# Two ordinary tiles instead of four at the head of each feed-forward stage, and paced bias transfers

**Profile.** The page is one execution under the profiler, slowest core; times in us unless marked ns, Lnnn a source line. Parts: engine busy times, 40 slices in busy tenths (PEclk is TensorE's granted clock), DMA queues, the critical chain, the costliest instruction groups (busy, mean ns, idle before and its releaser), DMA issues.

```text
span 2085.6 us, 34512 instructions
## 1 busy us (share of the span) xinstructions
PE 2036.5 (98%) x13775; PEld 1775.9 (85%) x13775; DVE 1558.3 (75%) x2293; ACT 1017.7 (49%) x1597; POOL 537.0 (26%) x431
## 2 busy tenths in 40 slices
PE   7999999999999999999999999999699999999998
PEld 6899998788888887999998899999565678999997
DVE  7777776595777898777776877776479857877775
ACT  5444444453445455444445544444267755544444
POOL 0334330001000002333420333342217412334330
PEclk9999999999999999999999999999899999999999
DMA  5333334332253423333323333334910112333332
GB/s 154 93 110 102 97 105 106 91 93 72 61 142 92 91 82 92 111 92 110 104 85 98 105 108 92 111 102 87 156 42 20 42 56 86 102 112 92 102 91 71
DMA packets 325284, 196.06 MB, mean 94 GB/s; under 512 B 14891, under 2 KB 317110, under 8 KB 325126
## 3 DMA queue, kind: packets, MB, share of 16 engines
q1 hardware_dynamic: 322502, 184.21, 30.5%
q0 software_dynamic: 2624, 9.67, 3.2%
HBM read 191.07 MB, written 2.79 MB: 93 GB/s over the span
## 4 chain that ended last, share of the span: by engine, by line
PE 63%; DVE 5%; DMA 2%; issue 2%; POOL 2%; ACT 1%; DVEq 0%; ACTq 0%; POOLq 0%
PE ps L1993 9%; PE ps L1995 9%; PE ps L1994 9%; PE ps L2058 4%; PE ps L2057 4%; PE ps L2059 4%; PE ps L1872 3%; PE ps L1871 3%; PE ps L1873 3%; DMA w_raw<-in_ffn_w_down 2%; PE ps L2565 1%; PE ps L2536 1%; POOL index_scores L541 1%; PE ps L2515 1%; PE ps L2078 1%
## 5 line engine op out<-in xcount | busy, mean ns | idle before, releaser
L1027 DVE TENSOR_TENSOR w_lo<-w_raw,w_hi 128x1024 fp32r<-128x1024 f32 (+1 forms) x351 | 425.7, 1213 | 72.3 <-ACT w_hi L563 72.2
L563 ACT ACTIVATE w_hi<-w_raw 128x1024 fp32r<-128x1024 f32 (+1 forms) x351 | 361.6, 1033 | 229.3 <-PE ps L1873 110.0
L472 POOL TENSOR_TENSOR sq<-w_raw 128x512 f32<-128x512 f32 x72 | 96.6, 1342 | 953.0 <-DMA w_raw<-in_ffn_w_up 923.5
L1995 PE MATMUL ps<-h_hi,w_lo 128*128 128x256 f32 x864 | 244.5, 283 | 0.0
L1993 PE MATMUL ps<-h_hi,w_hi 128*128 128x256 f32 x864 | 244.2, 283 | 0.0
L2057 PE MATMUL ps<-act_hi,w_hi 128*128 128x512 f32 x512 | 200.0, 391 | 0.0
L2058 PE MATMUL ps<-act_lo,w_hi 128*128 128x512 f32 x512 | 200.0, 391 | 0.0
L2059 PE MATMUL ps<-act_hi,w_lo 128*128 128x512 f32 x512 | 199.2, 389 | 0.0
L1993 PE MATMUL ps<-s_hi,mix_hi 128*128 128x256 f32 x576 | 164.4, 285 | 10.9 <-issue 8.2
L1993 PEld LDWEIGHTS ps<-h_hi,w_hi 128*128 128x128 f32 x864 | 165.6, 192 | 2.7
L1995 PEld LDWEIGHTS ps<-h_hi,w_lo 128*128 128x128 f32 x864 | 165.6, 192 | 0.0
(11 more groups left out here) (409 smaller groups left out, 5367.3 us busy)
## 6 DMA issues: line engine op xcount, KB each, us to landing
w_raw<-in_ffn_w_gate SPq DMA_DIRECT2D x88, 512.0 KB, 3.8
w_raw<-in_ffn_w_up SPq DMA_DIRECT2D x88, 512.0 KB, 3.8
w_raw<-in_ffn_w_down SPq DMA_DIRECT2D x64, 512.0 KB, 3.4
w_raw<-in_hy_w_in SPq DMA_DIRECT2D x44, 512.0 KB, 3.8
w_raw<-in_ffn_w_down SPq DMA_DIRECT2D x32, 384.0 KB, 3.5
w_raw<-in_hy_w_out SPq DMA_DIRECT2D x16, 512.0 KB, 3.9
acum_rows<-acum_scratch POOLq DMA_DIRECT2D x4, 1024.0 KB, 10.5
bias_rows<-line_scratch POOLq DMA_DIRECT2D x8, 512.0 KB, 24.0
```

Source lines behind the costliest of these rows:

```text
L563: act.activation(w_hi[:, s, 0:width[n]], w_raw[:, s, 0:width[n]], ACT.Copy).then_inc(hi_ready, 1)
L1027: dve.tensor_tensor(w_lo[:, s, 0:width[n]], w_raw[:, s, 0:width[n]], w_hi[:, s, 0:width[n]].bitcast(F32), ALU.subtract).then_inc(lo_ready, 1)
L1995: mm = pe.matmul(dst, wl, rh[:, k, :], start=False, stop=k == 3, skip_group_check=True)
```

**Old kernel.**

| what | value |
|---|---|
| median time of 3 runs | 2090.96 us (2090.89 to 2091.29) |
| profiled execution, its own time | 2087.45 us |
| its span | 2085.6 us |
| PE (TensorE) busy | 2036.5 us, 98% |
| DVE (VectorE) busy | 1558.3 us, 75% |
| ACT (ScalarE) busy | 1017.7 us, 49% |
| POOL (GpSimd) busy | 537.0 us, 26% |
| DVE L1027, one `w_lo` of 128x1024 | 1213 ns mean |
| DVE L1165, one `mix_lo` of 128x1536 | 1752 ns mean |
| DVE L1187, one product of 128x512 | 1468 ns mean |
| DVE L1173, one scaling of a gate (ffn2) | 684 ns |
| POOL L472, one of the four weight sums | 1342 ns mean |
| ACT L646, one `mix_hi` of 128x1536 | 1488 ns mean |
| a transfer of `bias_rows`, 512 KB | 24.0 us median to landing |
| GpSimd's DMA queue from 1400 to 1540 us | 4.72 MB, 26.0% of the 16 DMA engines' time |
| causal additions to `bias_rows` on POOL (L529) | from 1491.66 us, 13.08 us |
| first score addition on POOL (L536) | 1558.59 us |

**Computes.**

```python
def swiglu(h, wg, wu, wd):
    return (jax.nn.silu(h @ wg) * (h @ wu)) @ wd
...
    # SEQ = 512 tokens, D_MODEL = 1024, D_FF = 2816, DEPTH = 2
    for layer in range(DEPTH):
        h = rmsnorm(x, ffn_norm_g[layer, 0])
        x = x + 0.5 * swiglu(h, ffn_w_gate[layer, 0], ffn_w_up[layer, 0], ffn_w_down[layer, 0])
        h = rmsnorm(x, mix_norm_g[layer])
        ...
        # layer 0: x = x + gla_ssd_mixer(h, ...), layer 1: x = x + dsa_mixer(h, ..., rel_bias)
        h = rmsnorm(x, ffn_norm_g[layer, 1])
        x = x + 0.5 * swiglu(h, ffn_w_gate[layer, 1], ffn_w_up[layer, 1], ffn_w_down[layer, 1])
    return rmsnorm(x, final_norm_g)
```

**Change tried.**

- PLAIN goes from 4 to 2, so tiles 2 and 3 of each of the four feed-forward stages become block products; no down pack follows them. The order of the small steps on ScalarE and VectorE at the head of a stage is adapted, in ffn0 in another way than in the others.
- ScalarE copies the first partial product (`keep(f, 0)`) of some tiles earlier: ahead of `act_high` in the tiles that don't follow a tile with a down pack. In tiles 2 and 3, `keep(f, 1)` no longer has a third weight unit ahead of it.
- GpSimd issues the `bias_rows` transfers one at a time, each after one more unit has been used: the first when two down units of ffn2 are left, the last when five units of mix1 are used. The transfer of `w_uv_sb` follows; `causal_neg` is made ahead of them all.

```diff
@@ -60,7 +60,7 @@
 UC = KT * P
 HC = UC // 2
 PHASES = ((0, 4), (4, 4), (8, 4), (12, 4), (16, 6))
-PLAIN = 4
+PLAIN = 2
 BB, BA, BC = 0, 2, 6
 STAGES = ["ffn0", "mix0", "ffn1", "ffn2", "mix1", "ffn3"]
 
@@ -515,14 +515,15 @@
             if "mix1" in STAGES:
                 pool.wait_ge(prod_done, 5 * (FFNS.index("ffn2") + 1) * (FT - PLAIN))
 
-                for j, p0 in enumerate(range(0, P, SKEW)):
-                    lines = bass.AP(tensor=line_dram.tensor, offset=P - 1 - p0, ap=[[LINE - 1, SKEW], [SKEW * LINE, AH], [1, TOK]])
-                    pool.dma_start(bias_rows[p0:p0 + SKEW, :, :], lines).then_inc(pool_landed, 16)
-                pool.dma_start(w_uv_sb[:, :, :], a["dsa_w_uv"][0].rearrange("h c d -> c h d")).then_inc(pool_landed, 16)
                 pool.memset(causal_neg[:, :], 0.0).then_inc(a_cneg, 1)
                 pool.wait_ge(a_cneg, 1)
                 pool.affine_select(out=causal_neg[:, :], in_=causal_neg[:, :], compare_op=ALU.is_ge, fill=MASKED,
                                    base=0, pattern=[[-1, P]], channel_multiplier=1).then_inc(a_cneg, 1)
+                for j, p0 in enumerate(range(0, P, SKEW)):
+                    pool.wait_ge(unit_used, UB["mix1"] - 2 + j)
+                    lines = bass.AP(tensor=line_dram.tensor, offset=P - 1 - p0, ap=[[LINE - 1, SKEW], [SKEW * LINE, AH], [1, TOK]])
+                    pool.dma_start(bias_rows[p0:p0 + SKEW, :, :], lines).then_inc(pool_landed, 16)
+                pool.dma_start(w_uv_sb[:, :, :], a["dsa_w_uv"][0].rearrange("h c d -> c h d")).then_inc(pool_landed, 16)
                 pool.wait_ge(a_cneg, 2)
                 pool.wait_ge(pool_landed, BIAS_IN)
                 for h in range(AH):
@@ -645,25 +646,24 @@
                         act.wait_ge(prod_done, 5 * (k - 1))
                     act.activation(mix_hi[:, f % 2, :], mix_raw, ACT.Copy).then_inc(t_hi_ready, 1)
                 act.wait_ge(x_upd, XB[st])
+                if st == STAGES[0]:
+                    rms_out(st)
+                    produce_hi(n + 4)
                 for k in range(KT):
                     act.activation(s_raw[:, k, :], x[:, k, :], ACT.Copy, scale=gains[:, GAIN[st] + k:GAIN[st] + k + 1]).then_inc(s_hi_ready, 1)
-                produce_hi(n + 4)
-                rms_out(st)
+                if st == STAGES[0]:
+                    silu(0)
+                else:
+                    produce_hi(n + 4)
+                    rms_out(st)
                 s_high(0)
                 s_high(1)
-                silu(0)
+                if st != STAGES[0]:
+                    silu(0)
                 produce_hi(n + 5)
                 s_high(2)
                 act_high(0)
-                produce_hi(n + 6)
-                silu(1)
-                produce_hi(n + 7)
-                act_high(1)
                 t_high(PLAIN)
-                produce_hi(n + 8)
-                silu(2)
-                produce_hi(n + 9)
-                act_high(2)
                 if st == STAGES[0]:
                     line_out()
                 for f in range(PLAIN, FT):
@@ -672,15 +672,19 @@
                         silu(f - 1)
                     else:
                         silu_half(f - 1, 1)
+                    produce_hi(nxt_unit)
                     if f == PLAIN:
+                        keep(f, 0)
                         s_high(3)
-                    produce_hi(nxt_unit)
+                    elif f <= 4 or f - 1 == LAST + 4:
+                        keep(f, 0)
                     act_high(f - 1)
                     if f < FT - 1:
                         t_high(f + 1)
-                    keep(f, 0)
+                    if 4 <= f - 1 < LAST + 4:
+                        keep(f, 0)
                     produce_hi(nxt_unit + 1)
-                    if f >= LAST + 4:
+                    if not 4 <= f < LAST + 4:
                         keep(f, 1)
                         silu_half(f, 0)
                     else:
@@ -1222,26 +1226,22 @@
                     xt = x[:, d % KT:d % KT + 1, :]
                     dve.scalar_tensor_tensor(out=xt, in0=ps[:, 4 + j:5 + j, :], scalar=0.5, in1=xt,
                                              op0=ALU.mult, op1=ALU.add).then_inc(x_upd, 1)
-                h_sums()
-                produce_lo(n + 4)
+                if st == STAGES[0]:
+                    scaled(0)
+                    produce_lo(n + 4)
+                    h_sums()
+                else:
+                    h_sums()
+                    produce_lo(n + 4)
                 s_low(0)
-                scaled(0)
+                if st != STAGES[0]:
+                    scaled(0)
                 s_low(1)
                 product(0)
                 produce_lo(n + 5)
                 s_low(2)
                 act_low(0)
-                produce_lo(n + 6)
-                scaled(1)
-                product(1)
-                produce_lo(n + 7)
-                act_low(1)
                 t_low(PLAIN)
-                produce_lo(n + 8)
-                scaled(2)
-                product(2)
-                produce_lo(n + 9)
-                act_low(2)
                 for f in range(PLAIN, FT):
                     nxt_unit = gate_unit(st, f) + 2
                     added = 4 <= f - 1 < LAST + 4
@@ -1262,7 +1262,7 @@
                     produce_lo(nxt_unit + 1)
                     if f < FT - 1:
                         t_low(f + 1)
-                    if f < LAST + 4:
+                    if 4 <= f < LAST + 4:
                         produce_lo(nxt_unit + 2)
                     up_sums(f)
                 n = gate_unit(st, FT - 1) + 2
@@ -2090,17 +2090,12 @@
                 unit(n + 3, 3, h_hi, h_lo, KT)
                 if st == STAGES[0]:
                     pe.wait_ge(x_upd, KT)
-                for f in (2, 3):
-                    pe.wait_ge(gate_scaled, gb + f)
-                    unit(n + 2 * f, 2 * (f % 2), h_hi, h_lo, KT)
-                    pe.wait_ge(up_scaled, fb + f - 1)
-                    unit(n + 2 * f + 1, 2 * (f % 2) + 1, h_hi, h_lo, KT)
                 if st == STAGES[0]:
                     pe.wait_ge(rb_ready, 1)
                     bias_line_and_params()
                 for f in range(PLAIN, FT):
                     seven(f)
-                    if f < LAST + 4:
+                    if 4 <= f < LAST + 4:
                         down_pack(f)
                 n = gate_unit(st, FT - 1) + 2
                 for m in range(2):
```

**Estimate beforehand.** The prediction took TensorE to bound the kernel nearly everywhere, busy in 98% of the span. It summed 15.6 + 5 - 3 + 3 = about 20 us off 2091, so 2071 us, range 2062 to 2081 us.

**Outcome.** Change in run time: +1.4%.

The changed kernel takes 2121.17 us (median of 4 runs, 2118.33 to 2122.68) against 2091.02 us before: a ratio of 1.0142, with a 95% interval from 1.0125 to 1.016. It is 30 us slower, where 20 us faster were forecast. The profiled execution took 2118.33 us.

The account below looks back on a forecast made before the run.

Parts of the forecast that it names:

- the 6.5 us of the forecast: Feed-forward stages: eight tiles become block products, 10.1 us each instead of 10.9, saving 8 x 0.8 = 6.5 us.
- the price of the stage heads: Heads of the four feed-forward stages: 0.5 to 1 us of new waiting each, leaving 3 us of the 6.5.
- Its strongest case against itself: Paced transfers starve mix1's first units (15 us), VectorE 3 us late per head: about 2096 us; slower by over 0.2%: 0.03.
- 15.6 + 5 - 3 = 17.6 of the sum: Pacing: 15.6 us wait in ffn2's down units removed, 5 us of clock regained, 3 us given back in mix1.
- the 3: mix1: weights come later beside the paced bias transfers, giving back 3 us.
- forecast for 1535: GpSimd: bias whole at about 1520 us, its additions done by 1535, before GpSimd's scores need the engine.

**Why the prediction was wrong.**

**The main cause.** The kernel got 30 us slower because two ordinary tiles are too short to cover what the other engines must do before the first block products. This costs 54 us, and the paced transfers give back 24: with the pacing alone the kernel took 2067.0 us, with the whole change 2121.2 us, before 2091.0 us. In the changed kernel TensorE waits 30.1 us, in the four stage heads, for VectorE to scale tile 1's gate, 24.0 us in tiles 2 to 4 for ScalarE's copies of partial products, and 3.0 us for a `w_lo`. With the pacing alone the waits in the feed-forward stages are 14.5 us (3.4 for a gate, 8.3 put down to no releaser, 2.8 for copies).

**The 54 us add up.** The waits are 57.1 - 14.5 = 42.6 us more. The granted clock makes most of the rest: in the 80 us after the start of each feed-forward stage it was 0.89, 0.91, 0.94 and 0.94, and with the pacing alone 0.96, 1.00, 1.00 and 1.00. TensorE's busy time there times the missing part is 59.7 x 0.11 + 67.2 x 0.09 + 67.0 x 0.06 + 69.0 x 0.06 = 20.8 us, against 74.3 x 0.04 = 3.0, so about 18 us. The shorter block products save the 6.5 us of the forecast (8 tiles, 0.8 us each). 42.6 + 18 - 6.5 = 54. The clock's term is an estimate: the two profiled executions differ by 51.5 us, 44.0 of TensorE's idle time and 7.5 of its busy time, which would leave 7.5 + 6.5 = 14 us for the clock.

The clock's part is read in the timeline of TensorE in ffn1's head: starts are 0.12 us apart before the gap, and 0.21 us after it (256 columns at the 1.2 GHz level take 213 ns).

```profile
816.73 0.28 PE L1994 MATMUL ps<-h_lo,w_hi 128*128 128x256 f32 x1
816.85 0.28 PE L1995 MATMUL ps<-h_hi,w_lo 128*128 128x256 f32 x1
823.79 0.58 PE L1993 MATMUL ps<-h_hi,w_hi 128*128 128x256 f32 x1 [6.66 <-DVE silu_gate L1177]
824.18 0.41 PE L1994 MATMUL ps<-h_lo,w_hi 128*128 128x256 f32 x1
824.39 0.41 PE L1995 MATMUL ps<-h_hi,w_lo 128*128 128x256 f32 x1
```

The Trainium skill, "TensorE: Matmul & The Clock Gate", section "What's actually happening", says that a gate sets the clock by how busy the array has been lately, with 1.2 and 2.4 GHz as its levels. The trace agrees that waits are paid for again after they end, but not every one and not always at once: in this head the starts were 0.21 us apart for 4.7 us right behind the wait of 6.66 us, and for 3.2 and 3.4 us soon after the waits of 1.87 and 2.09 us; behind one of 2.23 us they stayed 0.12 us apart.

**The step that failed** was the price of the stage heads: the prediction knew that VectorE would have the same work before tile 2 that it had before tile 4, and booked 0.5 to 1 us of new waiting for each of four stages. It was about 11 us of waiting (42.6 / 4) and 3.5 to 4.5 us of clock. Its strongest case against itself took only 3 us per stage. It also started from a reading that the page before doesn't bear out, that TensorE has no wait inside the feed-forward stages. There were 14.2 us:

```profile
PE ps L1993 <- issue: 8.2, 4, 2.7
...
PE ps L1871 <- DVE silu_gate L1173: 3.4, 1, 3.4
PE ps L1993 <- ACT silu_gate L627: 2.6, 4, 0.6
```

The 8.2 us stand in the heads, once per stage, at the first block-product tile: in ffn1 TensorE went on at 830.07 us, right after ScalarE's copy of 829.60 us, which stood behind the `mix_hi` of the next tile. With four ordinary tiles the heads already had no slack on ScalarE. Two things were mis-sized.

- VectorE's queue up to tile 2 was never added up against TensorE's time. In ffn1's head of the changed kernel VectorE runs from 794.88 us to 823.66 us with 0.66 us of idle time, and only then has tile 1's gate been scaled. TensorE had ended tile 1 at 815.5 us, had made the first of tile 2's seven products, and stood for 6.66 us. About 3.2 of the 28.8 us are VectorE held up by GpSimd's sums (four instructions that took 1.94, 1.78, 1.57 and 2.28 us, for 1.22, 0.68, 1.22 and 1.22 us undisturbed). That this work is the cause, and not merely there, is shown by taking some of it away: with the activation sums cut to an eighth (about 3.8 us of VectorE per stage) the wait for the gate fell from 30.1 to 15.8 us and the time by 16.0 us, to 2105.2. The same cut with four ordinary tiles gave 4.6 us.
- Work per tile was not followed through its loop. `mix_raw` is one buffer, so GpSimd can't sum the weights of tile 3 before VectorE has made `mix_lo` of tile 2. From there it is 6.5 us of sums (823.31 to 829.8 us), 1.5 us of `mix_hi`, 1.0 us of `w_hi` and then the copy that tile 2 needs, at 832.27 us. In this head the `mix_lo` of tiles 2, 3, 4 and 5 start 12.1, 12.4 and 12.9 us apart, while a tile is 10.1 us of TensorE; the copies' waits of about 2 us each are the difference. Later in the stage they start some 15.5 us apart, with a down pack behind the tile (24 matmuls of 512 columns, 5.4 us of TensorE), and GpSimd waits there for a weight's transfer and no longer for `mix_lo`. Tiles 2 and 3 have no pack. With the copies of tiles 2 to 4 put ahead of this step in ScalarE's order the time fell by 12 us, to 2109.4 us, and 20.0 us of waits for other copies came instead.

**Other reasons were tried and fell.** With the scaling of tile 1 moved ahead in VectorE's order the kernel took 2127.1 us: the wait for the gate went from 30.1 to 7.9 us, and waits for `mix_lo`, `w_lo` and the copies took its place. With GpSimd's first sums some 11 us earlier it took 2120.9 us, no change: the wait for the gate went in the three stages touched, and a wait for the root of the row sums came, because the sums now held up VectorE's steps there. So neither the place of one instruction nor the late start of GpSimd is the cause by itself. How the 54 us divide between VectorE's queue and the loop over `mix_raw` was not separated further, since both start from the same `mix_lo`. The loop's part is read from the trace alone: no run gave `mix_raw` a second buffer, and none took GpSimd's sums off VectorE's way.

**What was right.** A block-product tile is shorter on TensorE, 84 x 0.120 = 10.1 us against 48 x 0.227 = 10.9 us; starts at full clock are 0.12 us apart in the changed kernel as well, though no run measured the saving of 6.5 us by itself. The pacing removed the wait of 15.6 us in the down units of ffn2, as forecast. It brought 24 us and not the 15.6 + 5 - 3 = 17.6 of the sum: the clock came back fully (1.00 in both stretches, after 0.88 and 0.89), the stretch with the hole being 22.4 us shorter and so 6.8 us more than the hole, and only 0.9 us of the 3 were given back in mix1, though the DMA engines' share was 1.03 again from 1490 to 1520 us. The pair of traces shows 20.6 us in all; the rest of the 24 is that the kernel before was 3.5 us under its median in its trace. GpSimd's additions to the bias ended at 1537.7 us, forecast for 1535, and its first score addition followed at once, so no more room was left there.

**What to carry to other kernels.**

Cheap filler work in front of a software pipeline is what hides its filling. Before it is replaced by work that is shorter on the bottleneck engine, add up every other engine's queue until the first item of the new kind can start, and follow each single buffer once around its loop; a share of busy time of 75% says nothing of a head where the same engine is at 100%. Where one queue's bulk transfers starve another's, issue them one by one, each after a step of work; here that gave back 0.9 us of 22.4, as they landed before they were needed.

**What the runs showed of the hardware.**

- GpSimd's sums and VectorE's instructions on SBUF take turns, and neither is slowed in proportion to its size. With GpSimd's sums moved to the row sums, its four instructions end at 802.74, 804.00, 805.23 and 806.58 us, and the four of VectorE's 128x4 steps that ran into them end at 802.77, 804.02, 805.25 and 806.59 us, after 1.08 to 1.22 us instead of 0.17. Larger ones show the same: `s_lo` of 128x1024 took 2.28 us instead of 1.22, and GpSimd's own sums up to 2.27 us instead of 1.3. A scaling of 128x512, with one of its two inputs in PSUM, took its usual 0.68 us beside a sum. The Trainium skill, "GPSIMD Engine Reference", section "Key points", says that GpSimd shares its SBUF interfaces with VectorE, and names two-input instructions and a 2-port mode as what collides. The trace agrees for `s_lo`, which has two inputs; two of the 128x4 steps are tensor-scalar instructions with one SBUF tensor each, and they were held too, in which mode the trace doesn't show.
- Starving went with how many transfers were outstanding, and not with the share: with nine issued together at a share of 1.02 ScalarE waited up to 19.5 us for a down weight, and with two or three under way, at a share of 1.03, no weight came too late for its use.
- The clock was halved behind short waits of TensorE: in ffn1's head of the changed kernel there were waits of 6.66, 2.23, 1.87 and 2.09 us, and three low stretches of 3 to 5 us followed. The mean clock of the 60 us from ffn1's mark on was 0.92, 0.91 and 0.83 in three stretches of 20 us.
